# Reordering a four-layer trunk: gating of unit rows, the place of two panel loads, mixer products and retention terms

## The edit

Six edits, none of which changes what is computed.

1. First mixer, loads: panels `f + 3` and `f + 4` of the output projection are asked for behind modulation panels 18 and 22, no longer ahead of 11 and 14.
2. First mixer, TensorE: product 14 runs with 12 and 13, ahead of the wait for the broadcast gates; each later one up to 16 moves up by one place.
3. Last row of the expert stage, layers 0 and 1: VectorE gates both halves of the unit rows (`y0`, `y1`) before it adds the second gather (`t1`).
4. Layers 0 and 2: ScalarE asks for the tables of the next mixer after the last row, behind the second gather, no longer within that row.
5. Layer 3: the first half of the first projection panel waits for the last down weights of the stage before, no longer for the second gather.
6. Retention: terms 5 to 9 of a head run behind its state update, no longer ahead of its turned queries.

```diff
-    woven = ((15, 16), (17, 18), (19,), (20, 21), (22,), (23,), (24,), (25,))
+    woven = ((16,), (17, 18), (19,), (20, 21), (22,), (23,), (24,), (25,))
...
         for st in range(9):
-            if st % 3 == 2:
-                load_next(f + 2 + st // 3)
+            if st == 2:
+                load_next(f + 2)
             load_ada(6 + st)
         for idx in range(15, WOVEN):
             load_ada(idx)
+            if idx in (18, 22):
+                load_next(f + 3 + (idx - 18) // 4)
...
                 if l % 3 == 0:
-                    sp.wait_ge(sem("y_gathered1"), 16 * l)
+                    sp.wait_ge(sem("rest_dn_landed"), 32 * l)
                 load_first_half(sp, f, l, 0)
...
+            for idx in range(WIDE_P, WIDE_P + 3):
+                pe_static_product(pe, idx)
             pe.wait_ge(sem("gate_bc"), 8)
-            pe_static_product(pe, WIDE_P)
-            pe_static_product(pe, WIDE_P + 1)
...
         if l == 0:
-            pe_static_product(pe, 14)
+            pe_static_product(pe, WIDE_P + 3)
         turn_probs(0)
...
-                panel_terms(h, 4, 10)
+                panel_terms(h, 4, 5)
                 dve.wait_ge(sem("ret_T_ps"), h + 1)
...
                     .then_inc(sem("ret_mid"), 1)
+                panel_terms(h, 5, 10)
 
                 atleast(dve, "ret_O_ps", h + 1)
...
-            for what, half in (("t0", "y0", "t1", "y1"), ("t0", "y0", "t1", "y1"), ("y0", "t0", "y1", "t1"), ("t0", "y0", "y1", "t1"))[l]:
+            for what, half in ("y0", "t0", "y1", "t1") if l == 2 else ("t0", "y0", "y1", "t1"):
...
-            if q == PAIRS and l % 2 == 0:
-                e.wait_ge(sem("row_gather"), piece_count(l, DUOS, PIECES - 1))
-                if l:
-                    late_tables()
-                else:
-                    e.dma_start(pool_m[:], A["k_pool"]).then_inc(sem("table_landed"), 16)
...
             more_quads(e, more, passes, l)
+            if l % 2 == 0:
+                e.wait_ge(sem("row_gather"), piece_count(l, DUOS, PIECES - 1))
+                e.wait_ge(sem("y_gathered1"), 16 * (l + 1))
+                if l:
+                    late_tables()
+                else:
+                    e.dma_start(pool_m[:], A["k_pool"]).then_inc(sem("table_landed"), 16)
```

## The program it belongs to

```python
for i in range(DEPTH):                                   # 4
    mp = _adaln(c_ctx[None, None, :], w_ada[i], b_ada[i])   # silu(c) @ w_ada + b, split in 6
    ms = _adaln(c[:, None, :], w_ada[i], b_ada[i])
    hp = _modulate(_rmsnorm(xp, norm1[i]), mp[0], mp[1])
    hs = _modulate(_rmsnorm(xs, norm1[i]), ms[0], ms[1])
    yp, ys = mixer(i % 3)(hp, hs)     # attention, pooling, retention
    xp = xp + mp[2] * yp
    xs = xs + ms[2] * ys
    ...                                # norm2, modulate
    xp = xp + mp[5] * _moe(hp, ...)    # top-1 group, top-2 experts of 256 hidden columns
    xs = xs + ms[5] * _moe(hs, ...)
```

## Baseline

| | us |
|---|---|
| median of 3 runs (lowest, highest) | 1462.2 (1456.86, 1465.32) |
| the profiled execution, its own time | 1453.25 |
| its span | 1451.4 |
| TensorE busy in the span | 1372.9 (95%) |
| VectorE busy | 749.0 (52%) |
| ScalarE busy | 307.6 (21%) |
| GpSimd busy | 92.2 (6%) |

### Profiler output for the unedited kernel

One profiled execution on the slowest core, in us unless ns is written; L12 is line 12 of the kernel. 1 busy time (PEld: TensorE's weight loads), 2 busy tenths in 40 slices (PEclk: granted clock), 3 DMA queues, 4 the chain that ended last, 5 costly groups with the idle time before them and its releaser, 6 DMA issues. The chain is left out here.

```text
span 1451.4 us, 18128 instructions
## 1 busy us (share of the span) xinstructions
PE 1372.9 (95%) x6705; PEld 729.7 (50%) x6705; DVE 749.0 (52%) x1860; ACT 307.6 (21%) x697; POOL 92.2 (6%) x102
## 2 busy tenths in 40 slices
PE   5998999999889999999999999999999899899996
PEld 2335544544366443556666666446443346555442
DVE  1154363654446544766676666206543657146445
ACT  2204413100143111611111111014010306241101
POOL 0000001000120001000000000010000110010003
PEclk9999999999999999999999999999999999999998
DMA  9988986999699997845556556157999951047995
GB/s 380 402 336 335 421 325 238 394 424 420 238 358 389 423 423 260 294 139 166 162 177 188 163 171 216 65 225 269 421 423 395 343 225 66 4 198 303 422 423 201
DMA packets 123972, 414.55 MB, mean 286 GB/s; under 512 B 7440, under 2 KB 63600, under 8 KB 89840
## 3 DMA queue, kind: packets, MB, share of 16 engines
q1 hardware_dynamic: 108512, 374.93, 66.5%
q10 hardware_dynamic: 11920, 25.94, 4.8%
q0 software_dynamic: 3456, 12.58, 2.5%
HBM read 391.89 MB, written 21.53 MB: 285 GB/s over the span
## 5 line engine op out<-in xcount | busy, mean ns | idle before, releaser
L1370 PE MATMUL bank<-gate_up_weights,hT_gathered 128*64 128x512 f32 (+1 forms) x1248 | 255.5, 599 | 3.4 <-DMA gate_up_weights<-in_gate_up_halves 3.4
L1133 PE MATMUL bank<-panel,hT 128*128 128x512 f32 x384 | 166.3, 592 | 0.6 <-DVE hT L1622 0.6
L1370 PEld LDWEIGHTS bank<-gate_up_weights,hT_gathered 128*64 128x64 f32 (+1 forms) x1248 | 81.6, 132 | 159.9 <-issue 159.4
L1385 PE MATMUL bank<-down_weights,actT 128*64 128x512 f32 (+1 forms) x640 | 131.5, 598 | 2.0 <-ACT actT L2781 1.9
L1917 DVE SCALAR_TENSOR_TENSOR ada_sums<-panel,cond_columns,ada_sums 128x384 f32<-128x384 f32 x224 | 121.2, 610 | 0.0
L1133 PEld LDWEIGHTS bank<-panel,hT 128*128 128x128 f32 x384 | 72.8, 190 | 88.7 <-issue 87.9
L2775 ACT ACTIVATE silu<-bank 128x256 f32<-128x256 f32 x36 | 13.9, 385 | 387.3 <-PE bank L1370 387.3
L786 PE MATMUL bank<-panel,oT 128*128 128x512 f32 x192 | 84.3, 595 | 1.3 <-ACT oT L2616 0.7
L2247 DVE TENSOR_TENSOR y_rows<-bank,gate_of_slot 128x512 f32<-128x512 f32 x64 | 44.3, 692 | 68.5 <-PE bank L1385 68.5
L1385 PEld LDWEIGHTS bank<-down_weights,actT 128*64 128x64 f32 (+1 forms) x640 | 37.7, 131 | 70.6 <-issue 63.5
L1664 DVE TENSOR_TENSOR residual_term<-bank,mixer_gate 128x512 f32<-128x512 f32 x24 | 16.4, 690 | 100.8 <-PE bank L786 41.2
(11 more groups left out here) (423 smaller groups left out, 1912.0 us busy)
## 6 DMA issues: line engine op xcount, KB each, us to landing
gate_up_weights<-in_gate_up_halves SPq DMA_DIRECT2D x126, 1024.0 KB, 13.4
down_weights<-in_down_rows SPq DMA_DIRECT2D x59, 1024.0 KB, 14.5
panel<-in_ada_panels SPq DMA_DIRECT2D x54, 1024.0 KB
panel<-in_w_ada SPq DMA_DIRECT2D x16, 1536.0 KB
ada_panel_third<-in_ada_panels SPq DMA_DIRECT2D x18, 1024.0 KB
y_by_slot<-y_rows ACTq DMA_DIRECT2D x32, 512.0 KB, 8.0
panel<-in_ret_w_in SPq DMA_DIRECT2D x15, 1024.0 KB
panel<-in_attn_w_qkv SPq DMA_DIRECT2D x4, 2048.0 KB
```

The costliest lines, as they stand in the source:

```text
L1133: last = PE.matmul(ps[t][:], hT[:, k, t * 128:(t + 1) * 128], panel[f % 2][:, k, :], start=k == 0, stop=k == KD - 1)
L1370: last = PE.matmul(ps[2][width * s:width * s + width, :], hT_of(k)[:, width * s:width * s + width], early_half[:, k] if early and s == 0 a ...
L1385: last = PE.matmul(ps[6 + half][width * s:width * s + width, :], actT[:, c, width * s:width * s + width], dn_ring[w][:, half, c, :], start ...
```

## Measured

Run time stayed within half a per cent, up by 0.31%.

The changed kernel takes 1461.87 us (median of 20 runs, 1456.59 to 1466.71), the kernel before 1456.33 us (median of 20 runs taken beside it, 1447.6 to 1465.32; the 1462.2 us shown above were its first three). The ratio is 1.0031, 95% interval 1.0016 to 1.0046: slower by about 4.5 us by the ratio (the medians differ by 5.5 us). The profiled execution of the changed kernel has a span of 1458.6 us against 1451.4 us, and a mean granted clock of TensorE of 0.983 against 0.99.

The account below looks back on a forecast made before the run. The prediction took the kernel as bound by TensorE and summed changes in its waits: +3 - 4 - 0.7 - 2.4 - 2 = -6.1 us, from 1462.2 us to 1456 us, range 1449 to 1464.

Parts of the forecast that it names:

- the sum: Whole kernel: TensorE's waits taken away or made, not busy time; +3 - 4 - 0.7 - 2.4 - 2 = -6.1 us.
- the first mixer: First mixer: thirteen panels of 4.96 us pass, panel 25 lands near 190.5 us against product start 187.99 us; 3 us lost.
- the end of the first expert stage: After the first expert stage: 2.98 us wait goes, scatter takes 4.56 us instead of 7.35, some returns; 4 us gained.
- a way to lose: Later pool table and earlier projection panel hold up TensorE, another 4 us; with 6 us in the mixer, about 1467 us.
- layer 1: Layer 1, end of its expert stage: its wait of 0.73 us goes; 0.7 us gained.
- the retention: Retention: five of ten terms leave the way of the first head's turned queries; 2.4 us of its 2.98 us wait go.
- layer 3: Layer 3: first half-panel asked for some 5 us earlier, 2.55 us wait goes, but it runs against gathers; 2 us gained.

## Looking back

### Why the prediction was wrong

**The main cause: the two output-projection panels were moved out of time in which the DMA engines idled, into a stretch in which the modulation panels already arrived only just in time.** With these two loads alone put back, the changed kernel took 1453.39 us instead of 1461.87 (ratio to the kernel before 0.9981 instead of 1.0031); with the loads and the order of the products both put back, 1453.01 us. Moved alone in the kernel before, the loads cost 0.77% (11 us), and the second of them alone 0.55% (8 us).

Forecast were 6.1 us gained, measured about 4.5 us lost. Two terms of the sum failed: in the traces the first mixer lost 8.1 us where I had booked 3, and the end of the first expert stage lost 2.2 us where I had booked 4 gained. That 1461.87 us lies within my range of 1449 to 1464 us is luck: I had counted from 1462.2 us, the median of the three runs shown, and 20 runs of the kernel before gave 1456.33 us. From there my sum gives 1450.2 us.

The mechanism is in the rows of the trace. Two windows of the kernel before (granted clock, DMA share and GB/s last), and under them its timeline of TensorE:

```profile
85.00:90.00 5.00, 5.00 (x25) 1.60 (x23) 1.05 (x2) 0.60 (x1) 0.00 (x0) 1.00 0.10 22
...
120.00:125.00 5.00, 3.94 (x37) 2.56 (x39) 3.64 (x13) 3.26 (x7) 0.89 (x2) 1.00 1.06 415
```

```profile
151.18 1.92 PE L760 MATMUL bank<-panel,cond_columns 128*32 128x512 f32 x16 [1.68 <-DMA panel<-in_ada_panels]
...
158.35 0.98 PE L872 MATMUL bank<-const_base,prob 128*128 128x128 f32 x7
...
166.44 1.92 PE L760 MATMUL bank<-panel,cond_columns 128*32 128x512 f32 x16 [1.26 <-DMA panel<-in_ada_panels]
```

The ring for modulation panels has three buffers, and panel 15 waits for product 12, which starts at 123.31 us before and at 121.64 us after; ahead of it the ring is full and the DMA engines have nothing to do unless another buffer is free. Before, the output-projection panels used that time: they were asked for at 88.21 and 114.96 us, each behind a stretch of idle DMA engines, and from 120 to 125 us the engines were full (1.06), where the changed kernel has 0.19. From 130 us on the transfers run at some 390 to 430 GB/s in both kernels, and the kernel before already waited 1.68 us for panel 18 and 1.26 us for panel 21. There was no lead to spend, so a panel of 2.1 MB put ahead of a modulation panel is paid for at that panel's product: 6.06 us at product 19 (behind the panel that follows 18) and 2.83 us at product 23 (behind the one that follows 22) in the changed kernel.

**The first mixer, forecast as 3 us lost: right mechanism, wrong size, 8.1 us in the trace.** Three terms were missing or small.
- I compared only the last panel, 25, with its product. Up to panel 19 six panels stood in the queue (15 to 18, the first output-projection panel, 19). By my own terms, a start at 124 us, 4.96 us for each and 2 us of first latency, panel 19 lands at 155.8 us, and TensorE was ready for product 19 at 152.08 us: a wait of 3.7 us that the sum did not hold. It came to 6.06 us. The rate was near the forecast; from 125 us to 158.14 us, where product 19 starts, the DMA engines moved 412 GB/s, 13.65 MB, which is 1.1 MB more than six panels, so loads queued behind were under way beside them.
- Which products wait is set by the place in the queue, not by the sum at the end. With the second panel alone moved, the sum gave no loss, and product 23 waited 4.22 us.
- TensorE's clock after a wait was left out. The two products and the transposes behind them took 3.64, 1.76, 2.74 and 1.76 us instead of 1.92, 0.98, 1.92 and 0.98, which is 4.1 us. Waits of 8.89 us instead of 2.94, plus 4.1 us, less 1.06 us and 0.5 us of small waits that went, make 8.5 us against the 8.1 us seen.

The Trainium skill, page "TensorE: Matmul & The Clock Gate", section "HAM oscillation — how this bites in real kernels", describes this pattern: waits for transfers let the array fall to half rate, and the work behind them starts cold. This case's trace agrees, with 0.70 and 0.61 of the clock granted in the ten microseconds from 155 us on, the levels being 1.2 and 2.4 GHz.

**The end of the first expert stage, forecast as 4 us gained: wrong, 2.2 us lost.** The step that failed took the scatter's wait as the limit. It went, as forecast, but two things stood behind it. First, the late pool table: asked for at 392.68 us behind the second gather, it landed 10.5 us later (6.5 us before), and the pooling matmuls waited 5.07 us and then ran at half rate, 7.09 us instead of 3.68. I had named this only as a way to lose. Second, the gathers and the norm: with the table asked for early again the pooling matmuls waited 4.05 us for the scaled rows, and the kernel gained only 2 us (1459.86 us). Without the late table, the stretch from the last row's turned `act` to the pooling projection took 33.83 us (table alone put back) and 31.09 us (mixer and table put back), against 32.56 us before. What the gating is worth by itself stays open; neither trace shows the 4 us.

On the late landing, the Trainium skill, page "DMA: Bandwidth & Descriptors", section "Issuing engines are not separate DMA queues", says that transfers asked for by different engines run on the same 16 DMA engines and interleave. The trace agrees: the table on ScalarE's queue took 10.5 us among the 1 MB parts that SyncE had asked for from 390.39 us on, and 6.5 us in the kernel before, where it was asked for ahead of them.

**What held.** In layer 1 the stretch from the last row to the retention's first gates lost its 0.73 us wait and became 0.5 us shorter (0.7 forecast). In the retention the first head's wait of 2.98 us went altogether, a gain of 2.96 us (2.4 forecast; from the gates to the first scores TensorE takes 10.3 us in all five traces with this edit and 13.2 to 13.3 us in the three without). The five terms behind the state update delay nothing there: from the scores to the next head's projection TensorE takes 7.25 us in both traces (620.15 to 627.40 us before, 629.12 to 636.37 us after). In layer 3 the earlier first half of the panel turned a wait of 2.55 us into 0.66 us, a gain of 1.2 us (2 forecast). Its size differs between executions: from the last row of stage 2 to the second tile's projection the five traces with the edit show 23.7 to 25.2 us, the three without 25.2 to 28.4 us. The four edits outside the first mixer gain 0.28%, about 4 us (1453.01 us with the mixer put back), where I had summed 9.1 us; the best of the kernels run here, with the mixer and the pool table put back, takes 1451.09 us, 0.9956 of the kernel before.

### What to carry to other kernels

Before a load is moved to a later place in a queue, look at what the DMA engines do at both places: a load that fills idle time held up nothing here, and between loads that arrive just in time it is paid for at the next product that waits for one of them (6.06 and 2.83 us here, for transfers of some 5 us each), plus the low clock of TensorE behind the wait (another 4.1 us). Compare every load in the queue with its use, not only the last. A stretch that already shows small waits for transfers has no lead to spend. And when a wait is taken away at a boundary, find the next two things that the same engine will wait for before booking the gain.

### What the runs showed that was not expected

- TensorE's clock fell after a wait of 2.83 us (product 23): the 5 us from 185 us on show 0.72 granted. After 1.68 us and 1.26 us in the trace before it did not fall. The length of one wait doesn't decide it, though. With the mixer and the pool table put back, the clock fell behind a wait of 1.83 us for panel 18 (0.66 from 150 to 155 us). With the mixer alone put back it fell to 0.66 from 130 to 135 us, behind waits of at most 1.11 us that the kernel before has too, at 1.00.
- One moved panel cost 8 us and two cost 11 us. By these medians the loss is not proportional to the bytes moved, but the intervals (0.36 to 0.74% and 0.61 to 0.93%) are too wide to show it. In the traces, one moved panel made one long wait with low clock behind it (4.22 us at product 23), and two made two.
- Low clock also appeared in stage 1 of the changed kernel where no edit acts and the wait ahead of it was the same 2.27 us as before; eight transposes took 1.94 us there instead of 1.06. What decides it between the two executions stays open.
